# Recurrent stage of a two-model block: E of four levels by one 32x32 block transpose of F on VectorE, every unit of a head on its own half of the partitions

**Profiler page.** How to read it: one execution, slowest core, us unless ns; L and a number is a source line. 1 busy time by engine, 2 the same in 40 slices (tenths; PEclk the granted TensorE clock), 3 DMA queues, 4 the chain that set the end, 5 groups by cost and what they waited for, 6 DMA issues and landing times. The chain is left out here.

```text
span 3971.6 us, 74880 instructions
## 1 busy us (share of the span) xinstructions
PE 3780.1 (95%) x32692; PEld 2773.2 (70%) x32692; DVE 2302.7 (58%) x3572; ACT 889.0 (22%) x1689; POOL 1164.1 (29%) x860
## 2 busy tenths in 40 slices
PE   8999999999999999999999788888899999999998
PEld 3588887758888855555555577777758888558445
DVE  4577725658565139934543355665416877662695
ACT  2311100110110020021102544444212222550102
POOL 0154444104445420001341422243013554103202
PEclk9999999999999999999999899999999999999999
DMA  2133223433442211111333411111202333211221
GB/s 80 54 138 136 99 94 121 178 117 127 149 149 85 75 53 43 43 43 64 111 100 103 168 50 47 43 36 36 82 21 74 103 115 101 73 38 56 74 64 53
DMA packets 196047, 336.79 MB, mean 85 GB/s; under 512 B 17040, under 2 KB 149136, under 8 KB 187280
## 3 DMA queue, kind: packets, MB, share of 16 engines
q1 hardware_dynamic: 192000, 321.59, 24.2%
q0 software_dynamic: 3728, 10.49, 1.0%
HBM read 285.91 MB, written 38.80 MB: 82 GB/s over the span
## 5 line engine op out<-in xcount | busy, mean ns | idle before, releaser
L1029 PE MATMUL lin_ps<-hn,ring 128*128 128x256 f32 (+1 forms) x3520 | 1001.1, 441 | 8.2 <-DVE hn L2588 5.1
L1029 PEld LDWEIGHTS lin_ps<-hn,ring 128*128 128x128 f32 x3520 | 667.8, 190 | 316.8 <-issue 249.9
L1029 PE MATMUL lin_ps<-arena 64*64 64x64 f32 (+5 forms) x9648 | 725.8, 262 | 69.9 <-issue 34.9
L1029 PE MATMUL lin_ps<-arena,ring 128*128 128x256 f32 (+1 forms) x3200 | 772.4, 396 | 11.0 <-DVE arena L3056 9.4
L1029 PEld LDWEIGHTS lin_ps<-arena,ring 128*128 128x128 f32 x3200 | 610.6, 191 | 136.5 <-issue 54.3
L1029 PEld LDWEIGHTS lin_ps<-arena 64*64 64x64 f32 (+2 forms) x9648 | 538.2, 145 | 186.5 <-issue 107.7
L2588 DVE SCALAR_TENSOR_TENSOR arena<-arena,vec 128x512 f32<-128x512 f32 (+2 forms) x491 | 384.5, 859 | 1.1
L1993 ACT ACTIVATE arena<-lin_ps 128x512 f32<-128x512 f32 (+3 forms) x375 | 191.7, 525 | 808.2 <-PE lin_ps L1029 739.7
L3544 POOL TENSOR_TENSOR arena<-ring 128x512 f32<-128x512 f32 x67 | 89.4, 1334 | 891.3 <-PE lin_ps L1029 530.8
L1029 PE MATMUL sum_ps<-arena 64*64 64x64 f32 (+1 forms) x7180 | 299.7, 225 | 21.2 <-issue 16.2
L3544 POOL TENSOR_TENSOR ring<-ring 128x512 f32<-128x512 f32 x67 | 102.9, 1536 | 731.9 <-PE lin_ps L1029 429.0
(11 more groups left out here) (279 smaller groups left out, 5003.2 us busy)
## 6 DMA issues: line engine op xcount, KB each, us to landing
ring<-w_up SPq DMA_DIRECT2D x32, 1024.0 KB, 5.7
ring<-w_down SPq DMA_DIRECT2D x32, 1024.0 KB, 5.0
arena<-w_mod SPq DMA_DIRECT2D x24, 1024.0 KB, 7.8
arena<-w_mod SPq DMA_DIRECT2D x12, 2048.0 KB, 7.7
features<-arena SPq DMA_DIRECT2D x64, 384.0 KB, 6.1
ring<-w_conv_in SPq DMA_DIRECT2D x16, 1024.0 KB, 5.8
ring<-w_attn SPq DMA_DIRECT2D x16, 1024.0 KB, 5.9
ring<-features SPq DMA_DIRECT2D x40, 384.0 KB, 3.4
```

The lines of the kernel that those rows point to most:

```text
L1029: return pe.matmul(out, lhsT, rhs, start=start, stop=stop)
```

**Starting point.**

| what | value |
|---|---|
| median of 3 runs | 3964.77 us (3962.76 to 3971.07) |
| time of the profiled execution | 3973.71 us |
| its span | 3971.6 us |
| granted TensorE clock, mean | 0.989 of full speed |
| PE busy | 3780.1 us (95%), 32692 matmul records |
| PEld busy | 2773.2 us (70%) |
| DVE busy | 2302.7 us (58%) |
| ACT busy | 889.0 us (22%) |
| POOL busy | 1164.1 us (29%) |
| PE busy in the 200 us from 2300 us, inside the recurrent stage | 171.33 us, clock 1.00 |
| DVE busy there | 114.88 us |
| ACT busy there | 88.77 us |

**Reference program.**

```python
def wkv_scan(state0, r, dec, k, v, kk, a, reverse):
    emit = r is not None

    def step(S, inp):
        d_t, k_t, v_t, kk_t, a_t = inp[:5]
        sa = jnp.einsum("bhvk,bhk->bhv", S, -kk_t)
        S = (S * d_t[:, :, None, :] + sa[..., None] * (kk_t * a_t)[:, :, None, :]
             + v_t[..., None] * k_t[:, :, None, :])
        out = jnp.einsum("bhvk,bhk->bhv", S, inp[5]) if emit else None
        return S, out

    xs = (dec, k, v, kk, a, r) if emit else (dec, k, v, kk, a)
    return lax.scan(step, state0, xs, reverse=reverse)
```

**Change tried.** F of a level is still made by products and a predicated copy. E of the start and of levels 1 to 4 is made by one VectorE transpose of F, which turns each 32x32 block in place; the fifth level, which joins blocks of 32, still has its product and copy. All units of a head, with z, x and u, now lie on one half of the partitions, so `crossed` gives way to `heads`, and the interleaved loops on TensorE are taken apart. The sums of the bonus use one bank of PSUM in two steps instead of two banks at once.

```diff
@@ TensorE: the products of a level
-                return crossed(z_ps[:, u, :], nq[G % 2][:, u, :], F_[G % 2][:, u, :])
+                return heads(z_ps[:, u, :], nq[G % 2][:, u, :], F_[G % 2][:, u, :])
...
-            def level_fz_ez(G, l, chain=None):
+            def level_fz(G, l):
 
                 pe.wait_ge(z_ev, 5 * G + l)
                 if l == 1:
                     pe.wait_ge(e_init, G + 1)
-                pe.wait_ge(e_ready, 5 * G + l - 1)
+                else:
+                    pe.wait_ge(e_ready, 5 * G + l - 1)
                 for u in range(UN):
-                    if l < 5:
-                        m = crossed(fz_ps[:, u, :], E_[G % 3][:, u, :], zc[:, u, :])
-                    e = heads(ez_ps[:, u, :], zc[:, u, :], E_[G % 3][:, u, :])
-                    if chain and u == 3:
+                    m = heads(fz_ps[:, u, :], E_[G % 3][:, u, :], zc[:, u, :])
+                    if G and u == 3:
                         chain_u(G - 1, l - 1)
-                if l < 5:
-                    m.then_inc(fz_mm, 1)
-                e.then_inc(ez_mm, 1)
+                m.then_inc(fz_mm, 1)
+
+            def last_ez(G):
+
+                pe.wait_ge(z_ev, 5 * G + 5)
+                pe.wait_ge(e_ready, 5 * G + 4)
+                for u in range(UN):
+                    m = heads(ez_ps[:, u, :], zc[:, u, :], E_[G % 3][:, u, :])
+                m.then_inc(ez_mm, 1)
...
@@ TensorE: the recurrence, c-th chunk of the group before (step_x and step_u take heads for crossed too)
-            def chain_xo(G, c):
+            def chain_x(G, c):
 
                 await_x(G, c)
-                if c:
-                    await_o(G, c - 1)
-                for d in range(2):
-                    m = step_x(G, c, d)
-                    if c:
-                        step_o(G, c - 1, d)
-                m.then_inc(x_mm, 1)
+                step_x(G, c, 0)
+                step_x(G, c, 1).then_inc(x_mm, 1)
+
+            def chain_o(G, c):
+
+                await_o(G, c)
+                step_o(G, c, 0)
+                m = step_o(G, c, 1)
+                if c == 3:
+                    m.then_inc(o_mm, 1)
...
@@ TensorE: the order within a group (the interleaving functions level_z_features, level_z_turned_ends and last_step_o go)
                 for l in range(1, 5):
+                    level_z(G, l)
+                    if G:
+                        chain_x(G - 1, l - 1)
                     if l < 3:
-                        level_z_features(G, l, 1, G, l - 1)
-                    elif last:
-                        level_z(G, l)
-                    elif l == 3:
-                        level_z_turned_ends(G, l, G + 1)
-                    else:
-                        level_z_features(G, l, 0, G + 1, 0)
-                    if G:
-                        chain_xo(G - 1, l - 1)
-                    level_fz_ez(G, l, chain=G)
+                        ready_k(G, l - 1)
+                        features(1, G, l - 1)
+                    elif l == 3 and not last:
+                        ready_ends(G + 1)
+                        ends(G + 1)
+                    elif not last:
+                        ready_b(G + 1, 0)
+                        features(0, G + 1, 0)
+                    level_fz(G, l)
                     if G:
                         chain_m(G - 1, l - 1)
+                        chain_o(G - 1, l - 1)
                     aside(G, l)
-                if last:
-                    level_z(G, 5)
-                    last_step_o(G - 1)
-                else:
-                    level_z_features(G, 5, 0, G + 1, 1, last_o=G - 1 if G else None)
+                level_z(G, 5)
+                if not last:
+                    ready_b(G + 1, 1)
+                    features(0, G + 1, 1)
                 aside(G, 5)
-                level_fz_ez(G, 5)
-                if not last:
-                    ends(G + 1)
+                last_ez(G)
...
@@ TensorE: the turning product that E of a group began with (turned_ends, the direct one, is kept and now called ends)
-            def ends(G):
-
-                pe.wait_ge(gram_act, 6 * G + 3)
-                if G % 3 == 0:
-                    pe.wait_ge(b_ev, 2 * (G // 3) + 1)
-                crossed(spare_ps, turn, flat(nq[G % 2])).then_inc(gram_mm, 1)
...
@@ ScalarE: E is no longer set to the identity (128x512, once a group)
-            def reset_e(G):
...
@@ VectorE
+            def turned(G, done):
+
+                e, f_ = E_[G % 3], F_[G % 2]
+                nc.vector.transpose(e, f_).then_inc(done, 1)
+
             def start_e(G):
 
-                dve.wait_ge(set_ready, 2 * G + 2)
-                met(gram_mm, ends_job(G))
-                nc.vector.copy_predicated(by_step(E_[G % 3]), level_mask(0, 0), by_step(fz_ps)).then_inc(e_init, 1)
+                dve.wait_ge(f_init, G + 1)
+                turned(G, e_init)
...
             def level_e(G, l):
 
-                met(ez_mm, 5 * G + l)
-                nc.vector.copy_predicated(by_step(E_[G % 3]), level_mask(l, 0), by_step(ez_ps)).then_inc(e_ready, 1)
+                if l < 5:
+                    dve.wait_ge(f_ready, 4 * G + l)
+                    turned(G, e_ready)
+                else:
+                    met(ez_mm, G + 1)
+                    nc.vector.copy_predicated(by_step(E_[G % 3]), level_mask(l, 0), by_step(ez_ps)).then_inc(e_ready, 1)
```

More of the change, by code:

```diff
@@ L647, in build @@
         pair_ps = out_ps[:, 1, :]
-        spare_ps = lin_ps[:, 1, 512:1024]
         STORES = 4 * KD
@@ L657, in half_group, with ends_job @@
             return v[:, 4 * half:4 * half + 4, :].rearrange("p (c d) t -> p c d t", d=2)
-        def turned_ends_job(G):
-            return 6 * G + 1
+        def ends_job(G):
+            return 5 * G + 1
         def b_job(G, half):
-            return 6 * G + 2 + half
-        def ends_job(G):
-            return 6 * G + 4
+            return 5 * G + 2 + half
         def k_job(G, half):
-            return 6 * G + 5 + half
+            return 5 * G + 4 + half
         def chunk_of(G, c, d):
@@ L1543, in key_spread, with bonus_sums @@
                 m.then_inc(kk_bc, 1)
[L1545 to L1549, removed]
-                else:
-                    pe.wait_ge(v_ev, 2 * j + 2)
-                mm(spare_ps, headones, bon[:, 0:512], True, True).then_inc(b_mm, 1)
-                mm(pair_ps[:, 0:256], headones, bon[:, 512:768], True, True).then_inc(b_mm, 1)
+            def bonus_sums(j, part):
+                if part:
+                    pe.wait_ge(b_ev, 2 * j + 1)
+                else:
+                    pe.wait_ge(bon_ready, j + 1)
+                    if j >= 2:
+                        pe.wait_ge(y_act, 2 * (j - 1))
+                    else:
+                        pe.wait_ge(v_ev, 2 * j + 2)
+                lo, n = (0, 512) if part == 0 else (512, 256)
+                mm(pair_ps[:, 0:n], headones, bon[:, lo:lo + n], True, True).then_inc(b_mm, 1)
             def values(j, part):
@@ L1589, in feature_unit, with end_unit @@
                 return heads(to, lhsT, moved[b][d][:, :, i, :])
-            def turned_end_unit(G, u):
+            def end_unit(G, u):
                 b, i, d = G // 3 % 2, chunk_of(G, u // 2, u % 2), u % 2
@@ L1616, in ends @@
             def ends(G):
-                pe.wait_ge(gram_act, 6 * G + 3)
-                if G % 3 == 0:
-                    pe.wait_ge(b_ev, 2 * (G // 3) + 1)
-                crossed(spare_ps, turn, flat(nq[G % 2])).then_inc(gram_mm, 1)
-            def turned_ends(G):
                 for u in range(UN):
-                    m = turned_end_unit(G, u)
+                    m = end_unit(G, u)
                 m.then_inc(gram_mm, 1)
@@ L1652, in level_z @@
                 m.then_inc(z_mm, 1)
[L1654 to L1661, removed]
-                        else:
[L1663 to L1684, removed]
-                for d in range(2):
-                    m = step_o(G, 3, d)
-                m.then_inc(o_mm, 1)
-            def level_fz_ez(G, l, chain=None):
+            def level_fz(G, l):
                 pe.wait_ge(z_ev, 5 * G + l)
@@ L1724, in step_x @@
                 if pos:
-                    crossed(x_ps[:, d, :], fA[j % 2][d][:, i, :], mst[pos % 2][:, d, :], True, False)
-                return crossed(x_ps[:, d, :], akm[G % 2][:, 2 * c + d, :], vst[j % 2][:, i, :], pos == 0, True)
+                    heads(x_ps[:, d, :], fA[j % 2][d][:, i, :], mst[pos % 2][:, d, :], True, False)
+                return heads(x_ps[:, d, :], akm[G % 2][:, 2 * c + d, :], vst[j % 2][:, i, :], pos == 0, True)
             def step_o(G, c, d):
@@ L1735, in step_o @@
                 return heads(o_, rkm[G % 2][:, u, :], vst[j % 2][:, i, :], False, True)
-            def chain_xo(G, c):
+            def chain_x(G, c):
                 await_x(G, c)
-                if c:
-                    await_o(G, c - 1)
-                for d in range(2):
-                    m = step_x(G, c, d)
-                    if c:
```

(76 more changed lines are left out.)

**Forecast.** TensorE was taken to be in front: 24.0 us of work plus 2.7 us of waits gave 26.7 us a group, 0.4 us more, about 10 us over 24 groups. Forecast 3974 us, range 3928 to 4020 us.

**Effect.** New time over old: 1.007, so slower.

| kernel | median us | runs | ratio to before, 95% interval |
|---|---|---|---|
| before | 3964.11 | 3962.76 to 3971.07, 4 runs | |
| after | 3993.61 | 3991.67 to 3996.26, 4 runs | 1.007, 1.0054 to 1.0086 |

The account below looks back on a forecast made before the run.

Parts of the forecast that it names:

- z no longer hides under the features, x no longer beside o: TensorE's levels: z adds 0.8 us in five levels, x 0.3 us in four, as all products share two halves.
- TensorE's work grows by 4.2 us a group, from about 20 to 24.0 us: TensorE's sum per group: 4.1 + 1.3 - 0.4 - 0.85, about 4.2 us more, paid mostly out of gaps.
- Most of the waits go: 2.7 of 6.5 us a group are left: TensorE's gaps: other products cover ScalarE's z copy and the copy into F; 2.7 us stays for handing over and group starts.
- ez runs beside fz nearly for nothing, 0.1 us a level: Interleaved fz and ez on TensorE: four products take hardly more than two, so removing ez returns about 0.1 us a level.
- The turning product goes, 0.85 us a group: TensorE's turning product of E is removed, saving roughly 0.85 us a group, estimated by its columns.
- The transpose takes 0.7 us and stays off the path: VectorE's transpose of F that makes E: estimated like the copy at 0.7 us, off the path.
- The strongest way to a faster time, gaps of 1.2 us a group because TensorE has 15% fewer instructions to be fed: Rival for TensorE's gaps: they shrink to 1.2 us, group 25.2 us, kernel 3938 us; faster had chance 0.37.

Follow-up runs that it names:

- one half alone: Kernel before with every crossed product written to its own half, E products and interleaved order kept; 4107.73 us, ratio 1.0353.

**Why the kernel became slower, and where the prediction was right and wrong.**

The main cause of the 29.5 us: with every unit of a head on its own half of the partitions, all 64x64 products of the two heads fall on the same two quarters of TensorE's array (a quarter is one half of the partitions for the operands with one half for the output), and products that had run beside each other run one after the other. With that part alone, the products for E kept, the kernel took 4107.7 us, 3.5% over the kernel before. The other part works the other way: with the transposes alone, the products left on four quarters, it took 3925.9 us, 1.1% under. Together they measure as follows (medians, and us for each of the 24 groups):

| | E by products | E by transposes |
|---|---|---|
| products on four quarters | 3967 (26.34 a group) | 3926 (24.36) |
| products on two quarters | 4108 (32.00) | 3994 (27.36), the change |

The parts are not independent. On two quarters the E products and the turning product cost 4.65 us a group, as they add to a serial sum; on four they cost 1.98 us. The table's last cell also has the new order of the loops and the bonus in two steps, which no run took apart. The sums leave next to nothing for them: with all products on two quarters, the 32 pairs of ez are 3.7 us a group at 0.117 us, and the turning product took 0.88 us there, so that 32.00 - 3.7 - 0.88 = 27.4 us is left (an estimate), against the 27.36 us measured.

The Trainium skill, TensorEngine Tiling (Array Packing), section Key Properties, says: "Different tiles can execute LdWeights and Matmul in parallel". The traces agree: four records of fz and ez start each 0.06 us when the two products lie on different quarters, and each 0.12 us or so when they share them.

Point by point:

- *z no longer hides under the features, x no longer beside o.* Right as a mechanism, too large for z, which was put at 4.1 us more work a group. In the kernel before, z put apart from the features and the direct product made TensorE busy for 2.7 us more a group (22.8 to 25.5 us) and idle for 1.7 us less, so that it cost 1.02 us a group and 29 us in all (3996.2 us). In the kernel after, x takes 0.47 us of its own in a level; no run priced it by itself.
- *TensorE's work grows by 4.2 us a group, from about 20 to 24.0 us.* The growth came out right, 4.1 us, partly by luck, since its term for z was too large and its term for ez too small. Both ends of it were mis-sized: TensorE is busy 22.8 us a group before (433.19 of 500 us, times 26.34) and 26.9 us after (492.08 of 500 us, times 27.36). The share before could be read from the page: 171.33 busy of 200 us is 22.6 of 26.3 us. One error was the rate. A pair of products was put at 0.107 us, from the time between the first and the last start of six pairs; counted to the start of what follows, the same six pairs take 0.69 us, 0.115 each, and eight pairs of z in the kernel after take 0.93 us, 0.117 each. One level of the kernel after, 5.23 us from z to z, has 40 such pairs, 0.4 us more than reckoned, and its 128x128 product with the change of shape around it took 0.3 us more than reckoned.
- *Most of the waits go: 2.7 of 6.5 us a group are left.* Right in direction, wrong in both sizes. There were only 3.5 us of idle time a group to take from, and 0.43 us is left in the kernel after (1.6% of the stage). So 3.1 us came out of the gaps and not 3.8 us, and that is the 0.7 us a group by which the forecast was low. Apart from that the two sizes, too little work and too much waiting, cancel: both were split from the same known sum, the 26.3 us of the kernel before. The forecast of 3974 us was 20 us low, with the right sign and inside its range; "slower" had been given a chance of 0.48.
- *ez runs beside fz nearly for nothing, 0.1 us a level.* Wrong. With the ez products put back unused, the kernel that has the transposes alone went from 3925.9 to 3974.8 us: 48.9 / 96 = 0.51 us a level, or 2.0 us a group. Of these, 0.8 us are busy time (21.2 to 22.1 us) and 1.7 us are stops of TensorE for which the profile names no releaser (41.0 us of 500 before, 8.2 us without ez, 39.3 us with it back), while its other waits shrank by 0.5 us. What the stops are, the traces show, as told below: TensorE waits for its next block of instructions, and 64 products more a group need one block more.
- *The turning product goes, 0.85 us a group.* Right in size where it stands alone: it took 0.88 us with all products on two quarters. On four quarters no gain from it was seen: the kernel with the transposes and the unused ez has lost it too and took 3974.8 us, beside 3967.4 us for the kernel before (VectorE has more to do in it, so this is no clean price).
- *The transpose takes 0.7 us and stays off the path.* Right in size, 0.71 us, and nearly so for the path: done twice, it cost 12 of the 84 us added.
- *The strongest way to a faster time, gaps of 1.2 us a group because TensorE has 15% fewer instructions to be fed.* The reason given holds: the stops with no releaser, which are waits for instructions, went from 41.0 us of 500 to none. The gaps shrank even further, to 0.43 us, and the kernel was slower all the same, since the work filled them.

**What to carry to other kernels.**

Before moving small products to other partitions, note which quarters of the array they share with their neighbours in the program: the 16 ez products of a level cost 0.51 us on quarters of their own and about 0.93 us (eight pairs at 0.117 us) on shared ones. If a step can be taken off TensorE, try it first with the layout left as it is, writing the result to the half where the old product had put it; here that turned a loss of 0.7% into a gain of 1.1%. And when summing the work of an engine that will have no gaps left, measure the rate from the first start of an unbroken stretch to the start of what follows it, since an error of 0.01 us a pair comes back at every product; and check the sum against the busy time that the page already shows. Where an engine stops and the profile names no releaser, set the stops beside the packets of the instruction queue: a product that runs beside another still has to be fetched.

**What the runs showed of the hardware.**

TensorE stopped inside the densest loops where the profile names nothing to wait for. In the kernel before, in the middle of the fz and ez loop, between two units that have no semaphore between them:

```profile
2578.04 0.34 PE L1029 MATMUL lin_ps<-arena 64*64 64x64 f32 x6
2578.88 0.27 PE L1029 MATMUL sum_ps<-arena 64*64 64x64 f32 x2 [0.49 <-issue]
2578.89 0.27 PE L1029 MATMUL lin_ps<-arena 64*64 64x64 f32 x2
```

The DMA view of the same 500 us has a queue of instructions, in blocks of 16 KB; before, then after:

```profile
q8 instruction: 125, 2.05, 1.7%
```

```profile
q8 instruction: 100, 1.64, 1.4%
```

These blocks are TensorE's: in all six kernels below, one comes for each 252 to 256 of its records (matmuls and weight loads). And the stops are waits for them. In the four kernels that have stops, each of the 152 ends 1.2 to 1.6 us after a block has landed (the one shown ends 1.24 us after a landing at 2577.64), while only one in ten of all matmul records starts that long after a landing.

| kernel | matmul records a us | blocks in 500 us | stops put down to issue, us of 500 |
|---|---|---|---|
| before | 31.5 | 125 | 41.0 |
| transposes, ez unused | 31.1 | 122 | 39.3 |
| z apart | 30.4 | 119 | 21.2 |
| transposes alone | 28.6 | 113 | 8.2 |
| one half alone | 25.8 | 102 | none |
| after | 25.6 | 100 | none |

No two blocks started closer than 3.24 us in any of them. A block holds about 127 matmul records, so that a dense stretch is fed by at most some 39 a microsecond (an estimate, 127 / 3.24). On four quarters, at four records each 0.06 us, a block is used up in 1.9 us; on two, at four each 0.117 us, it lasts 3.7 us. This fits the table: the stops come with dense loops on four quarters and are gone on two. What sets the 3.24 us stays open, and no run changed the supply of instructions by itself.

While they run, products on four quarters go at double the rate of those on two: fz and ez start four records each 0.06 us in the kernel before, and each 0.12 us or so where they share quarters. VectorE's transpose of float32 took 0.71 us for 128 x 512 and 0.71 us for 64 x 512, with the result on the same or on the other half of the partitions: half the partitions saved no time, so the crossed form costs twice the instructions and twice the time.
